# Input tiles in pairs, and the first pair's key products inside the value stage, in a hybrid encoder layer on eight cores

### What is the reference?

```python
h = RMSNorm(x); [q|k|v|u] = h @ w_in                      # 1024 -> 4 x 512 columns
attn = chunk_band_attention(q, k, v, rel_bias)            # 8 heads of 64, own chunk + 8 before
pool = multiscale_pool(u) (windows 2/4/8/16) @ w_pool * pool_scale
x += RMSNorm(concat[attn, pool] @ w_out)
x += RMSNorm(square(relu(RMSNorm(x) @ w_ff1)) @ w_ff2)    # 1024 -> 4096 -> 1024
x += RMSNorm(sigmoid(x @ w_ple_gate) * (p @ w_ple))
RMSNorm(x) = x * rsqrt(mean(x*x) + 1e-6) * g
```

### What was edited?

Input tiles 2 to 7 come in three transfers of two tiles each, with one semaphore per pair, in place of six transfers. The key weights of the first head pair leave the ring for a place of their own and come in three parts, for input tiles 0, 1 to 3 and 4 to 7, issued among the value weights and input tiles; ACT and DVE split each part after input tiles 0, 1 and 3. TensorE makes the first pair's six key products of input tile k right after the value products of tile k. The sum of squares goes into bank 5 and into the free columns of banks 6 and 7, in three parts. The key stage behind the values falls away, and six weight tiles are issued ahead of the caches, where it was four.

```diff
@@ -74,9 +74,13 @@
 FIRST_TILES = 2
+SPLIT_AT = (0, 1, 3)
 FIRST_X = C_KEYS + FIRST_TILES * P
 WARM_UP = 9
+
+KEY_PARTS = ((0, 1), (1, 4), (4, 8))
+SUM_PARTS = ((0, 346, 5, 128), (346, 522, 6, HALF_KEYS), (522, XC, 7, HALF_KEYS))
@@ -90,7 +94,7 @@
 def slots_before(r):
-    return sum(2 if t in SPLIT else 1 for t in range(r))
+    return sum(2 if t in SPLIT else 1 for t in range(r) if t != W_K0)
@@ -99,13 +103,13 @@
-    return len([t for t in range(r + 1) if slot_of(t) == slot_of(r)])
+    return len([t for t in range(r + 1) if t != W_K0 and slot_of(t) == slot_of(r)])
...
     mine = {slot_of(r)} | ({slot_of(r) + 1} if r in SPLIT else set())
-    return max(t for t in range(r) if mine & ({slot_of(t)} | ({slot_of(t) + 1} if t in SPLIT else set())))
+    return max(t for t in range(r) if t != W_K0 and mine & ({slot_of(t)} | ({slot_of(t) + 1} if t in SPLIT else set())))
@@ -171,6 +175,9 @@
     v_raw = [at(f"v_raw{i}", [KT * P], ("late", o + 4 * KT * U_COLS + i * SLOT)) for i in range(W_K0 - W_V)]
+    k0_at = o + 4 * KT * U_COLS + (W_K0 - W_V) * SLOT
+    k0_raw, k0_hi = at("k0_raw", [KT, P], ("late", k0_at)), at("k0_hi", [KT, P], ("late", k0_at + SLOT), F32R)
+    k0_lo = at("k0_lo", [KT, P], ("late", k0_at), F32R)
     pt = late("pt", [KEY_TILES, 2, P])
@@ -339,8 +347,12 @@
                 to = v_raw[r - W_V] if r < W_K0 else w_raw[slot_of(r)]
                 sp.dma_start(to[:, :], w_stream[r]).then_inc(raw_in[slot_of(r)], 16)
-            def load_x(k):
-                sp.dma_start(x_raw[:, k, :], x_t[:, k, :]).then_inc(x_in[k], 16)
+            def load_x(lo, hi):
+                sp.dma_start(x_raw[:, lo:hi, :], x_t[:, lo:hi, :]).then_inc(x_in[lo], 16)
+
+            def load_keys(i):
+                lo, hi = KEY_PARTS[i]
+                sp.dma_start(k0_raw[:, lo:hi, :], w_stream[W_K0, :, lo * P:hi * P].rearrange("p (k n) -> p k n", n=P)).then_inc(k0_in[i], 16)
             def load_bias(h):
                 if h >= 2:
@@ -356,16 +368,19 @@
             sp.dma_start(x_raw[:, 0, FIRST_X:XC], x_t[:, 0, FIRST_X:XC]).then_inc(x_in[0], 16)
-            load_x(1)
+            load_keys(0)
+            load_x(1, 2)
             sp.dma_start(v_raw[0][:, D_ATTN:2 * D_ATTN], w_stream[W_V, :, D_ATTN:2 * D_ATTN]).then_inc(raw_in[0], 16)
+            load_keys(1)
             for i in range(1, 4):
                 load(i)
-                load_x(2 * i)
-                load_x(2 * i + 1)
+                load_x(2 * i, 2 * i + 2)
+                if i == 1:
+                    load_keys(2)
             load_bias(0)
...
             sp.dma_start(xa[:, :, :], x_t[:, :, C_OWN:C_OWN + OWN]).then_inc(xa_in, 16)
-            for r in range(W_K0, W_Q + 3):
+            for r in range(W_Q, W_U + 2):
                 load(r)
@@ -382,7 +397,7 @@
             sp.dma_start(p_own[:, :, :], p_t).then_inc(p_in, 16)
-            for r in range(W_Q + 3, W_K1):
+            for r in range(W_U + 2, W_K1):
                 load(r)
@@ -438,6 +453,15 @@
             def token_tile(t):
                 return slice(C_KEYS + P * t, C_KEYS + P * (t + 1))
+            def first_keys(k):
+
+                pe.wait_ge(k0_low, 1 + [lo <= k < hi for lo, hi in KEY_PARTS].index(True))
+                for c in range(2):
+                    col = slice(C_KEYS + c * HALF_KEYS, C_KEYS + (c + 1) * HALF_KEYS)
+                    mm = mm3(ps[:, 6 + c, 0:HALF_KEYS], k0_hi[:, k, :], k0_lo[:, k, :], xs[:, k, 0, col], xs[:, k, 1, col], k == 0, k == KT - 1)
+                    if k == KT - 1:
+                        mm.then_inc(w_used if c else k_mm, 1)
+
             def sample_values(ks):
                 pe.wait_ge(sample_gained, ks[-1] + 1)
@@ -457,8 +481,8 @@
                     pe.wait_ge(ss_sum, KT)
-                    for i in range(2):
-                        mm = pe.matmul(ps[:, 6 + i, 0:XC // 2], ones[:, :], ss[:, i * XC // 2:(i + 1) * XC // 2], start=True, stop=True)
+                    for lo, hi, bank, c in SUM_PARTS:
+                        mm = pe.matmul(ps[:, bank, c:c + hi - lo], ones[:, :], ss[:, lo:hi], start=(bank == 5), stop=True, skip_group_check=True)
                     mm.then_inc(in_mm, 1)
@@ -491,9 +515,11 @@
                     if last:
                         mm.then_inc(v_mm, 1)
                 if last:
+                    pe.wait_ge(in_root, len(SUM_PARTS))
                     mm = sample_values(range(KT))
                 if k % 2:
                     mm.then_inc(w_used, 1)
+                first_keys(k)
             def keys(j, quarter):
@@ -501,12 +527,9 @@
                 s = slot_of(k_tile(j))
                 hi, lo = by_k(w_part[s + 1]), by_k(w_part[s])
                 if quarter == 0:
-                    pe.wait_ge(wk_low, j + 1)
+                    pe.wait_ge(wk_low, j)
                 if half == 0:
-                    if j == 0:
-                        pe.wait_ge(in_root, 2)
-                    else:
-                        pe.wait_ge(k_t, 2 * (j - 1) + c + 1)
+                    pe.wait_ge(k_t, 2 * (j - 1) + c + 1)
                 col = slice(C_KEYS + c * HALF_KEYS, C_KEYS + (c + 1) * HALF_KEYS)
                 for k in range(4 * half, 4 * half + 4):
                     mm = mm3(ps[:, 6 + c, 0:HALF_KEYS], hi[:, k, :], lo[:, k, :], xs[:, k, 0, col], xs[:, k, 1, col], k == 0, k == KT - 1)
@@ -519,9 +542,6 @@
                 mm.then_inc(w_used, 1)
-
-            for quarter in range(4):
-                keys(0, quarter)
@@ -822,10 +842,15 @@
                     times(xs[:, k, 0, 0:lo], x_raw[:, k, 0:lo], vec[:, G_PRE, k:k + 1]).then_inc(x_first, 1)
-                act.wait_ge(x_in[k], 16)
+                act.wait_ge(x_in[k if k < 2 else k // 2 * 2], 16)
                 times(xs[:, k, 0, lo:XC], x_raw[:, k, lo:XC], vec[:, G_PRE, k:k + 1]).then_inc(x_high, 1)
...
                     split_values()
+                if k in SPLIT_AT:
+                    i = SPLIT_AT.index(k)
+                    lo, hi = KEY_PARTS[i]
+                    act.wait_ge(k0_in[i], 16)
+                    copy(k0_hi[:, lo:hi, :], k0_raw[:, lo:hi, :]).then_inc(k0_high, 1)
@@ -836,11 +861,9 @@
-            split_keys(0)
-
             act.wait_ge(in_mm, 1)
-            for i in range(2):
-                root(rb[:, i * XC // 2:(i + 1) * XC // 2], ps[:, 6 + i, 0:XC // 2]).then_inc(in_root, 1)
+            for lo, hi, bank, c in SUM_PARTS:
+                root(rb[:, lo:hi], ps[:, bank, c:c + hi - lo]).then_inc(in_root, 1)
@@ -985,12 +1008,17 @@
                     split_values()
-                dve.wait_ge(x_in[k], 16)
+                dve.wait_ge(x_in[k if k < 2 else k // 2 * 2], 16)
                 dve.tensor_scalar(xg_s[:, k, :], x_raw[:, k, C_SAMPLE:XC], vec[:, G_PRE, k:k + 1], 1.0, ALU.mult, ALU.mult).then_inc(sample_gained, 1)
...
                     split_values()
+                if k in SPLIT_AT:
+                    i = SPLIT_AT.index(k)
+                    lo, hi = KEY_PARTS[i]
+                    dve.wait_ge(k0_high, i + 1)
+                    sub(k0_lo[:, lo:hi, :], k0_raw[:, lo:hi, :], k0_hi[:, lo:hi, :]).then_inc(k0_low, 1)
                 if k:
@@ -998,11 +1026,10 @@
                 s = slot_of(k_tile(j))
-                dve.wait_ge(wk_high, j + 1)
+                dve.wait_ge(wk_high, j)
                 sub(w_part[s][:, :], w_raw[s][:, :], w_part[s + 1][:, :]).then_inc(wk_low, 1)
-            split_keys(0)
-            dve.wait_ge(in_root, 2)
+            dve.wait_ge(in_root, len(SUM_PARTS))
             dve.wait_ge(const_made, 5)
@@ -1197,7 +1224,7 @@
             for k in range(KT):
-                pool.wait_ge(x_in[k], 16)
+                pool.wait_ge(x_in[k if k < 2 else k // 2 * 2], 16)
                 if k == 0:
```

More of the change, by code:

```diff
@@ L242, in sem @@
             return ctx.enter_context(nc.semaphore(name))
-        x_in = [sem(f"x_in{k}") for k in range(KT)]
+        x_in = {k: sem(f"x_in{k}") for k in (0, 1, 2, 4, 6)}
         first_half_in, first_x_in, x_first = sem("first_half_in"), sem("first_x_in"), sem("x_first")
@@ L252, in build @@
         wv_first_high = sem("wv_first_high")
+        k0_in, k0_high, k0_low = [sem(f"k0_in{i}") for i in range(len(KEY_PARTS))], sem("k0_high"), sem("k0_low")
         wv_high, wv_low, wk_high, wk_low, w_used = sem("wv_high"), sem("wv_low"), sem("wk_high"), sem("wk_low"), sem("w_used")
```

### What did one profiled run look like?

One profiled execution on the slowest core, in us unless ns is written; L12 is line 12 of the kernel. 1 busy time (PEld: TensorE's weight loads), 2 busy tenths in 40 slices (PEclk: granted clock), 3 DMA queues, 4 the chain that ended last, 5 costly groups with the idle time before them and its releaser, 6 DMA issues.

```text
span 264.9 us, 4846 instructions; the slowest of 8 cores (263.2 to 264.9 us)
## 1 busy us (share of the span) xinstructions
PE 256.4 (97%) x2097; PEld 242.0 (91%) x2097; DVE 81.5 (31%) x178; ACT 65.9 (25%) x127; POOL 27.1 (10%) x44
## 2 busy tenths in 40 slices
PE   8799999999999999999999999999999999999992
PEld 7578879999989988999999999999999999998981
DVE  2579762015543525029024011110000000206154
ACT  3598162013333353422102111110000000004141
POOL 2164000002900000201700000000000000001000
PEclk9999999999999999999999999999999999999998
DMA  6999599767453819999999999999999997000002
GB/s 133 248 317 296 217 293 309 262 235 217 131 174 110 238 37 288 291 316 352 327 338 344 263 314 334 342 337 320 355 273 296 350 325 277 4 0 2 0 0 82
DMA packets 21812, 61.87 MB, mean 234 GB/s; under 512 B 4096, under 2 KB 6400, under 8 KB 21536
## 3 DMA queue, kind: packets, MB, share of 16 engines
q1 hardware_dynamic: 21504, 61.41, 73.6%
q10 hardware_dynamic: 288, 0.16, 0.2%
HBM read 60.30 MB, written 1.26 MB: 232 GB/s over the span
## 4 chain that ended last, share of the span: by engine, by line
PE 90%; DMA 4%; DVE 1%; ACT 1%; SPq 1%; POOL 1%; issue 0%; POOLq 0%; DVEq 0%; ACTq 0%
PE ps L643 33%; PE ps L770 22%; PE ps L520 6%; DMA x_raw<-x_t 4%; PE ps L427 4%; PE ps L429 4%; PE ps L428 4%; PE ps L483 3%; PE ps L487 3%; PE ps L490 3%; PE ps L549 2%; PE ps L579 2%; PE ps L564 2%; PE ps L708 1%; PE ps L448 1%; DVE yg L962 1%
## 5 line engine op out<-in xcount | busy, mean ns | idle before, releaser
L643 PE MATMUL ps<-xg,w_raw 128*128 128x132 f32 x512 | 58.0, 276 | 0.2 <-DVE xg L962 0.2
L643 PEld LDWEIGHTS ps<-xg,w_raw 128*128 128x128 f32 x512 | 57.7, 190 | 0.4 <-DVE xg L962 0.4
L770 PE MATMUL ps<-hid,w_raw 128*128 128x132 f32 x512 | 57.8, 276 | 0.0
L770 PEld LDWEIGHTS ps<-hid,w_raw 128*128 128x128 f32 x512 | 57.7, 190 | 0.0
L427 PE MATMUL ps<-xs,w_part 128*128 128x336 f32 x64 | 21.2, 331 | 0.0
L429 PE MATMUL ps<-xs,w_part 128*128 128x336 f32 x64 | 20.3, 317 | 0.0
L428 PE MATMUL ps<-xs,w_part 128*128 128x336 f32 x64 | 20.2, 316 | 0.0
L909 ACT ACTIVATE sq<-ps 128x396 f32<-128x396 f32 (+1 forms) x8 | 3.1, 391 | 61.3 <-PE ps L770 55.4
L1155 DVE SCALAR_TENSOR_TENSOR hr<-ps,rf 128x264 f32<-128x264 f32 x16 | 6.7, 431 | 35.5 <-PE ps L643 35.3
L520 PE MATMUL ps<-xg_own,w_raw 128*128 128x132 f32 (+1 forms) x128 | 16.3, 289 | 0.0
L520 PEld LDWEIGHTS ps<-xg_own,w_raw 128*128 128x128 f32 x128 | 16.2, 190 | 0.0
(11 more groups left out here) (139 smaller groups left out, 279.0 us busy)
## 6 DMA issues: line engine op xcount, KB each, us to landing
w_raw<-w_stream SPq DMA_DIRECT2D x94, 512.0 KB, 16.7
bias<-bias_p SPq DMA_DIRECT2D x8, 320.0 KB, 3.6
x_raw<-x_t SPq DMA_DIRECT2D x7, 346.0 KB, 11.0
v_raw<-w_stream SPq DMA_DIRECT2D x3, 512.0 KB, 10.3
kc<-cache_k SPq DMA_DIRECT2D x1, 1024.0 KB, 8.6
vc<-cache_v SPq DMA_DIRECT2D x1, 1024.0 KB, 11.8
xa<-x_t SPq DMA_DIRECT2D x1, 528.0 KB, 15.9
v_raw<-w_stream SPq DMA_DIRECT2D x2, 256.0 KB, 5.6
```

The source lines that it names most:

```text
L643: mm = pe.matmul(out, w[:, k, :], right(k), start=(first and k == ks[0]), stop=(last and k == ks[-1]), skip_group_check=shared)
L770: mm = pe.matmul(out_at(1, m), w[:, k, :], hid[:, f, :], start=(f == 0), stop=(f == FT - 1))
```

### What were the times without the change?

| | |
|---|---|
| time, median of 3 runs | 266.93 us (266.52 to 268.35) |
| time of the profiled execution | 266.94 us |
| its span on the slowest core (core 1) | 264.9 us (263.2 to 264.9 over the cores) |
| granted TensorE clock, core 1 | 0.996 |
| PE busy | 256.4 us (97%) |
| DVE / ACT / POOL busy | 81.5 / 65.9 / 27.1 us |
| PE busy from 15 to 20 us, and in each 5 us from 20 to 60 us | 4.77 us, and 5.00 us |
| DMA, mean over the span | 234 GB/s |

### Did it help?

The kernel now needs 3.7% more time.

The changed kernel takes 276.69 us (median of 6 runs, 275.89 to 277.70), against 266.58 us for the kernel before on the same chip (6 runs, 266.44 to 268.35). The ratio is 1.0372, with a 95% interval of 1.0337 to 1.0407: 10 us slower.

The account below looks back on a forecast made before the run. The prediction took TensorE to bound the kernel, with only two waits, 1.92 us, to win; 0.86 us and 1.0 us would stay idle, 1.86 us in all, so the gain is eaten: 266.7 us, range 265.0 to 268.5 us.

Parts of the forecast that it names:

- Its own sum: TensorE's idle time in the value stage: 0.86 us plus 1.0 us, 1.86 us against 1.92 us before, so no gain.
- The step that failed: Behind the value stage: roots, value evacuations and query weights all early enough to keep TensorE fed, so no loss there.
- the forecast of no gain: Value stage: key products fill waits totalling 1.92 us, but larger, later transfers leave 1.86 us idle.
- Tile 2's wait: TensorE ahead of input tile 2's value products: input put off from 15.23 to 17.07 us, 1.0 us idle.
- The first wait: TensorE ahead of tile 1's value products, for value weights: 1.60 + 0.2 - 0.94 = 0.86 us idle.
- its two waits: TensorE before the change: 1.6 us ahead of tile 1's value products, 0.3 us ahead of tile 2's; 1.92 us together.
- The slower case named in the prediction: Value stage: eight cores drawing on memory land each part about 1.5 us later, both waits grow by that, 269.8 us.

### Why was the prediction wrong?

The prediction said 266.7 us, with a range of 265.0 to 268.5 us; it is 276.7 us, 3.7% slower. Its own sum, 1.86 us of idle time in place of 1.92 us, gives 266.9 us from the 266.93 us of before; the 0.2 us do not matter beside the 10 us.

**The cause.** The biases of the attention stage come late. Weight tiles go through a ring of eight buffers (slots), and a load waits until the tile last in its slot has been used. With the first key tile, which took two slots, out of the ring, every later tile's slot up to the fourth pair's key tile moves by two, and the first output weight tiles land in the slots of the next pair's key tile. SyncE issues its transfers in one order and stops in front of such a load until the key products are done; the biases of the next head pair stand behind. On core 1 the first of these, for the second pair, were issued at 75.6 us and not at 67.3 us and let softmax start only some 5 us after the scores were there; with them softmax, transposes and the sample's weights were late. Three experiments show it. With the old slot numbers put back (and four weight tiles in place of six issued ahead of the caches), and all else of the value stage left as changed, the kernel takes 267.6 us, 1.0032 of the kernel before (0.998 to 1.0084). With the new slots but the biases issued ahead of the weights it took 268.8 and 266.3 us, in one run each (the first had a wait of 2.4 us at the very start of the value stage on one core, which the change of order does not touch). And with these waits of SyncE alone added to the kernel before, it took 276.6 us, in one run.

**The step that failed** is the last of the sum, which put everything behind the value stage at nothing: "Behind it, the roots, the value evacuations and the query weights are all early enough to keep TensorE fed". Each of the three was early: PE waited for none of them. But the list ended at the queries, while the diff changes how slots are counted for every later tile of the ring. In its place stood three waits of SyncE, 33.2 us in all, and behind them 8.4 us of waits of PE that were not there before. Counting on through the fourth pair's key tile would have shown the first output weight tile on a slot of the second pair's key tile. The chain of waits of the kernel before could not show it, as PE never waited there; SyncE's issues in the timeline could, with biases issued at 67.26 us between two groups of weight loads.

**The size of the loss.** On core 1 the span grew by 10.7 us: 7.9 us more in which PE is not busy, and 2.8 us more in which it is. The second part is clock, behind the two longest waits. After the wait of 3.8 us PE's table by stretches, for 84 to 90 us, reads (PE and PEld busy, then the other engines, the granted clock, DMA share, GB/s):

```profile
84.00:86.00 2.00, 2.00 (x12) 2.00 (x13) 0.88 (x3) 0.71 (x1) 0.00 (x0) 0.68 0.00 0
86.00:88.00 2.00, 2.00 (x9) 1.94 (x9) 0.10 (x1) 0.00 (x0) 0.00 (x0) 0.50 0.00 0
88.00:90.00 2.00, 2.00 (x16) 2.00 (x15) 0.41 (x1) 0.70 (x1) 0.00 (x0) 0.96 0.00 0
```

0.50 is 1.2 GHz, the lower of its two levels, and in the chain of what ended last a key product goes from 0.15 us to 0.28 us there. From start to start, five transposes and twelve key products take 3.77 us (83.89 to 87.66 us), where the same row of work took 2.40 us before (81.17 to 83.57 us). Behind the wait of 2.9 us for the sample's weights the clock reads 0.51 from 112 to 114 us and 0.64 from 114 to 116 us, and the products from 112.19 to 116.02 us took 3.83 us where they had taken 2.37 us (102.92 to 105.29 us). The two come to 2.8 us. The Trainium skill (TensorE: Matmul & The Clock Gate, Part 1: The HAM clock gate) has the same two levels, 1.2 and 2.4 GHz, set by how busy TensorE has been; the trace agrees, with 0.50 from 86 to 88 us, behind the wait, and with 1.00 from 76 to 94 us in the run with the old slot numbers, where PE was busy all the time.

**How it feeds itself.** The profile's chain of what ended last gives 6% of the span to the biases. A stretch of the chain, from the third pair's key products to its softmax, in start, duration and what it was:

```profile
87.58 0.29 PE ps L444
...
87.89 0.34 SPq L348
...
88.28 0.43 SPq L348
...
88.75 7.08 DMA bias<-bias_p
...
95.95 0.69 DVE prob L1085
...
98.58 0.77 PE ps L584 x5
```

The third pair's last key product frees the slots, two loads of 512 KB go out, then the biases, and these take 7.1 us behind them. But the third pair's key products are also what fills PE around the second pair's transposes, so they end only after the second pair's softmax has come. One pair's delay is handed on to the next. At the end the fourth pair's softmax holds up ACT, and the sample's turned weights come 2.9 us late.

**What held, and what was luck.** The prediction had the value stage gain nothing, because the larger transfers eat what the key products fill. With the old slot numbers put back the kernel takes 267.6 us and is no faster, and over the eight cores the queries start at a median of 45.56 us before and 45.52 us after, so the forecast of no gain held. Its terms did so only in part. Tile 2's wait was 0.9 us on core 1 where 1.0 us was forecast. That the pair is to blame for it is not settled: with the tiles one by one that wait is nearly gone, but the time is the same, 267.6 us with either. The first wait, ahead of tile 1's value products, was to be 0.86 us and was none on core 1, since they started at 10.40 us, ahead of the 11.18 us of before and not behind it. So 1.86 us of idle time were forecast and 0.9 us measured behind the first products, and that nothing was gained all the same is partly luck. Core 1 was also a poor sample: its queries started last of the eight before, at 46.82 us against the median of 45.56 us, and where its two waits came to 1.92 us, the other seven cores had 0.6 to 1.2 us to win. The slower case named in the prediction, 269.8 us with the memory drawn on by all cores in the value stage, had the wrong mechanism: it needed some 3 us more of waits in the value stage than the 1.86 us of the sum, and core 1 had 0.9 us there, with 0.5 us ahead of its first products.

### What carries over to other kernels?

When a tile leaves a ring, renumber the whole ring on paper, up to the point where the numbering starts anew and through the loads that follow it, and ask of each load whose slot it now waits for. In a queue that issues in order a wait is paid by all that stands behind it, so put small transfers with a near deadline ahead of large ones that may block. And read more than one core before a wait of a microsecond is called a gain.

### What did the runs show of the hardware?

With the late biases the cores are not late alike. In all six executions of the changed kernel, of cores 0 and 1, 2 and 3, 4 and 5, 6 and 7, exactly one of each two took 265.0 to 268.7 us and the other 271.8 to 275.6 us, now the one, now the other; the profiled one reads:

```profile
core 0: 268.5 us, clock 0.993
core 1: 275.6 us, clock 0.988
core 2: 272.8 us, clock 0.987
core 3: 265.2 us, clock 1.000
core 4: 272.7 us, clock 0.985
core 5: 265.6 us, clock 0.996
core 6: 274.1 us, clock 0.985
core 7: 267.1 us, clock 0.997
```

The kernel before with the added waits does the same (265.4 and 271.3, 272.7 and 267.0, 268.0 and 274.5, 266.1 and 271.6 us). In the profiled execution the median bias transfer took 5.2 us on core 3 and 6.9 us on core 2, 5.5 us on core 0 and 7.5 us on core 1. The faster core of each two loses little by the late biases: 265.2 to 268.5 us, beside 263.2 to 264.9 us for all cores of the kernel before. In both profiled executions the core whose biases for the second pair were issued first is the faster one of its two, in eight of eight cases, by a lead of 0.3 to 3.4 us (core 0 at 74.59 us and core 1 at 75.61 us). The Trainium skill (HBM Reference, Specifications (TRN2)) has it that the two cores of a pair share the bandwidth of one memory. If cores 0 and 1, 2 and 3 and so on are such pairs, the spans fit that, with the core whose loads go out first served first and the other falling a step behind; no run here varied it, so this is argued and not shown.
